# A diffusion-transformer layer: projections begin on half of the modulation, four units side by side, then four one by one, with nine unused products in TensorE's first pauses

## The chip, the cores and the metric

The kernel runs on one core of a Trainium2 chip. The metric is the device time of one execution in microseconds (us), the median of three runs: 2000.5 us, from 1999.81 to 2002.34. Engines are named as in the profile: PE is TensorE (matrix products and transposes), DVE is VectorE, ACT is ScalarE, POOL is GpSimd, SP is the engine that issues most DMAs. A difference of 0.2% (4 us) is about what a measurement of this kernel can tell from none.

## The reference, cut to what matters

One layer over 1024 latent tokens and 256 context tokens of width 1024. The change lies wholly in what comes first: the modulation (a silu of the conditioning vector, times a matrix), the modulated norm of the tokens, the combined input projection, and the rotary embedding.

```python
mod = jax.nn.silu(c) @ w_mod[l] + b_mod[l]
mod_c = jax.nn.silu(c_ctx) @ w_mod[l] + b_mod[l]
sh1, sc1, gt1, sh2, sc2, gt2 = jnp.split(mod[:, None, :], N_MOD, axis=-1)
csh1, csc1, cgt1, csh2, csc2, cgt2 = jnp.split(mod_c, N_MOD)
h = modulate(rmsnorm(x, g_pre_mix[l]), sh1, sc1)
hc = modulate(rmsnorm(ctx, g_pre_mix[l]), csh1, csc1)
dq, dk, dv, gq, gk, gv = project(h, w_in[l], q_norm_g[l], k_norm_g[l])
dqc, dkc, dvc, gqc, gkc, gvc = project(hc, w_in[l], q_norm_g[l], k_norm_g[l])
dq, dk = rope_2d(dq, ang_row, ang_col), rope_2d(dk, ang_row, ang_col)
mixed = mix_groups(dq, jnp.concatenate([dkc, dk], axis=1), jnp.concatenate([dvc, dv], axis=1), ...)
x = x + gt1 * rmsnorm(mixed @ w_out[l], g_post_mix[l])
y = moe(modulate(rmsnorm(x, g_pre_ffn[l]), sh2, sc2), ...)
x = x + gt2 * rmsnorm(y, g_post_ffn[l])
```

## The kernel before, in words

The program has three parts in a row: `front` (all up to the projected and rotated queries, keys and values), `attention`, and `tail` (output projection, routing, experts). Only `front` is changed. Each engine has its own list of instructions, written out by hand in the order in which it issues them; semaphores are the only ties between the lists, so an instruction that waits holds up all that stands behind it on its engine.

**Modulation.** Of the 12 column blocks of `w_mod` the first four (shift and scale of the first norm) are needed at once. Each is loaded as a slab of 2 MB (`w_mod_first`, SP's queue), multiplied by the two silu vectors (`mod_products`, L639: 16 passes on PE), copied to SBUF by DVE (`mod_part`, L511), and turned into per-partition columns by four small products (L671, `ps_spread`). When all four are through, DVE makes the shift and scale columns `mod_cols` (L586, L589).

**Tokens.** Ten tiles of 128 tokens are loaded, in the order 2 to 9, then 0 and 1 (`XORDER`; 0 and 1 are the context). For each, ACT sums the squares (`square`, L380), POOL takes the inverse root (L255, L258) and DVE scales the tile (`x_norm`, L500). The tiles form three groups: 2 to 5, 6 to 9, and 0 and 1. A "turn" (g, k) transposes the k-th 128 columns of a whole group on PE into one of two PSUM buffers (`t_h`, L650); ACT applies shift and scale and rounds to the high part `hT_high` (`h_high`, L400); DVE computes the same once more exactly into the single buffer `h_exact` (L528) and subtracts (`hT_low`, L530). Weights are split likewise (`w_high` L391 on ACT, `w_low` L518 on DVE).

**Projection.** `w_in` is cut into five chunks of columns; a unit is one chunk for one token tile: 8 steps k of three products (high times high, low times high, high times low), 24 products of 512 columns, summed in one of four PSUM banks (L689). Units 0 to 9 are the ten tiles of the first chunk (keys of the differential heads). Before, they run one after another; unit 0 is interleaved with the turns of its own group, units 2 and 3 with those of the second, 4 to 7 with those of the third. A finished unit is copied out by ACT (`out_chunk`, L429, which frees its bank), rotated by DVE (`rotary`, L570 to L578), transposed on PE two units later (`t_qk`, L659) and split and stored (`turned_high` L410, `turned_low` L537). The rest of the modulation (32 half slabs through `w_mod_later`) is interleaved from unit 8 on.

## Time and profile before

| | |
|---|---|
| median of three runs | 2000.5 us |
| the profiled execution, first to last instruction (span) | 1993.3 us |
| median less span (what lies around it) | 7.2 us |
| PE busy | 1849.7 us (93%) |
| DVE, ACT, POOL busy | 64%, 56%, 37% |
| granted TensorE clock, mean | 0.974 |

The trace gives the profiled execution's span and no time of its own around it; the 7.2 us are taken from the median. Times in a trace are from the span's start. Granted clock 1.00 is TensorE's level of 2.4 GHz, 0.50 the one of 1.2 GHz. A product of a matrix of full 32-bit floats appears as two passes.

### The profile page before, as it was taken

The numbers are of one execution on the slowest core, as the hardware profiler recorded it, in microseconds if no ns is written. First come the engines' busy times: TensorE is split into PE (matmuls) and PEld (weight loads), VectorE is DVE, ScalarE is ACT, GpSimd is POOL, SyncE is SP. The second block draws the span as 40 slices with busy tenths as digits, with TensorE's granted clock in tenths as the row PEclk, the third lists the DMA queues.
The fourth block names the chain that finished last, engine by engine and source line by source line (L and its number), as shares of the span: only waits on it lengthen the run. The fifth ranks groups of instructions, "written<-read, shape, count | busy, mean of one in ns | idle before, by whom it ended". The sixth has DMA issues, their size and how long they took to land.

```text
span 1993.3 us, 42261 instructions
## 1 busy us (share of the span) xinstructions
PE 1849.7 (93%) x12486; PEld 1018.4 (51%) x12487; DVE 1273.7 (64%) x2155; ACT 1109.9 (56%) x1520; POOL 740.3 (37%) x1115
## 2 busy tenths in 40 slices
PE   4899989798999999898988999999999999999995
PEld 1687767565666656576643343333343334344432
DVE  2854275455888855476444676776767677776666
ACT  2422121465666656532323677777777777777772
POOL 1101021221011111025443566656656665656652
PEclk8999999799999999999989999999999999999998
DMA  8365345435344232169535889799999899899975
GB/s 289 111 179 184 126 127 150 113 93 121 87 116 106 53 87 41 49 212 155 113 89 166 308 288 345 222 351 332 355 355 352 272 347 359 279 346 340 296 237 213
DMA packets 154071, 416.80 MB, mean 209 GB/s; under 512 B 22177, under 2 KB 77345, under 8 KB 129105
## 3 DMA queue, kind: packets, MB, share of 16 engines
q1 hardware_dynamic: 94466, 302.87, 43.3%
q0 software_dynamic: 49808, 95.89, 20.3%
q10 hardware_dynamic: 9712, 16.99, 2.7%
q8 instruction: 43, 0.70, 0.2%
q14 instruction: 42, 0.34, 0.1%
HBM read 351.50 MB, written 83.67 MB: 218 GB/s over the span
## 4 chain that ended last, share of the span: by engine, by line
DMA 25%; PE 20%; issue 5%; POOL 3%; DVE 3%; POOLq 1%; ACT 1%; DVEq 0%; SPq 0%; ACTq 0%
DMA y_scratch<-e_y,e_target_index 22%; PE ps_rg L2193 7%; PE ps_d L2209 3%; PE ps_y L2102 2%; PE ps_rg L2121 2%; PE ps_d L2140 1%; DMA gathered<-h_scratch,e_gather_index 1%; POOL e_weight L1568 1%; PE ps_d L2102 1%; PE ps_y L2177 1%; DMA x_in<-in_tokens 1%; PE ps_rg L2196 1%; DMA e_token<-slot_scratch,e_slot_row 1%; POOL gathered L1581 1%; PE ps_rg L2112 0%
## 5 line engine op out<-in xcount | busy, mean ns | idle before, releaser
L2193 PE MATMUL ps_rg<-weight_slabs,gatheredT 128*32 128x512 f32 x3456 | 509.5, 594 | 2.3 <-ACT weight_slabs L1703 1.0
L2196 PE MATMUL ps_rg<-w_experts_gate_up,gatheredT 128*32 (+1 forms) x1152 | 508.3, 594 | 0.0
L1963 DVE COPY weight_slabs<-w_experts_gate_up 128x1024 f32 x576 | 372.2, 707 | 43.2 <-PE ps_rg L2193 40.3
L1703 ACT ACTIVATE weight_slabs<-w_experts_gate_up 128x1024 f32 x288 | 304.5, 1058 | 69.9 <-PE ps_rg L2193 50.3
L1971 DVE COPY weight_slabs<-w_experts_down 128x1024 f32 x288 | 194.0, 716 | 152.1 <-PE ps_rg L2193 147.1
L2193 PEld LDWEIGHTS ps_rg<-weight_slabs,gatheredT 128*32 128x32 f32 x3456 | 139.7, 110 | 281.8 <-issue 254.9
L990 DVE TENSOR_REDUCE neg_max<-ps_scores 128x1 f32<-128x1280 f32 x128 | 190.1, 1489 | 133.2 <-PE ps_scores L1091 133.0
L2209 PE MATMUL ps_d<-weight_slabs,e_actT 128*32 128x512 f32 x1728 | 260.2, 592 | 2.2 <-ACT weight_slabs L1709 2.2
L2213 PE MATMUL ps_d<-w_experts_down,e_actT 128*32 x576 | 258.9, 592 | 0.0
L1596 POOL DMA_INDIRECT y_scratch<-e_y,e_target_index x72 | 133.4, 1853 | 134.8 <-DMA y_scratch<-e_y,e_target_index 99.4
L1709 ACT ACTIVATE weight_slabs<-w_experts_down 128x1024 f32 x144 | 152.3, 1058 | 54.7 <-PE ps_rg L2193 49.3
L948 ACT ACTIVATE probs<-ps_scores,neg_max 128x1280 f32<-128x1280 f32 x96 | 127.6, 1329 | 94.2 <-DVE neg_max L990 94.0
L1568 POOL COPY e_weight<-gathered 128x1 f32 (+3 forms) x288 | 145.4, 505 | 58.8 <-POOL e_weight L1568 57.9
L1105 PE MATMUL ps_scores<-ident,probs 128*128 128x128 f32 x960 | 144.8, 280 | 20.9 <-DVE probsT L1012 8.6
L689 PE MATMUL ps_chunk<-w_in_high,hT_high 128*128 128x512 f32 (+1 forms) x368 | 143.8, 391 | 12.5 <-DVE w_in_low L518 6.4
L2209 PEld LDWEIGHTS ps_d<-weight_slabs,e_actT 128*32 128x32 f32 x1728 | 73.3, 110 | 152.8 <-issue 139.2
L957 ACT ACTIVATE probsT<-ps_scores 128x512 f32<-128x512 f32 x184 | 109.3, 595 | 75.3 <-PE ps_scores L1105 73.1
L1105 PEld LDWEIGHTS ps_scores<-ident,probs 128*128 128x128 f32 x960 | 107.8, 142 | 83.6 <-ACT probsT L957 47.4
L689 PE MATMUL ps_chunk<-w_in_high,hT_low 128*128 128x512 f32 (+1 forms) x368 | 137.2, 373 | 0.0
L689 PE MATMUL ps_chunk<-w_in_low,hT_high 128*128 128x512 f32 (+1 forms) x368 | 137.1, 372 | 0.0
L2196 PEld LDWEIGHTS ps_rg<-w_experts_gate_up,gatheredT 128*32 128x32 f32 x1152 | 120.9, 110 | 10.9
L1555 POOL DMA_INDIRECT e_token<-slot_scratch,e_slot_row x76 | 93.6, 1231 | 67.1 <-POOL e_slot_row L1552 64.9
(327 smaller groups left out, 3101.8 us busy)
## 6 DMA issues: line engine op xcount, KB each, us to landing
w_experts_gate_up<-in_w_exp_gate SPq DMA_DIRECT2D x64, 1024.0 KB, 6.4
w_experts_gate_up<-in_w_exp_up SPq DMA_DIRECT2D x64, 1024.0 KB, 9.6
w_experts_down<-in_w_exp_down SPq DMA_DIRECT2D x64, 1024.0 KB, 10.6
w_mod_later<-in_w_mod ACTq DMA_DIRECT2D x32, 512.0 KB, 4.6
w_mod_first<-in_w_mod SPq DMA_DIRECT2D x4, 2048.0 KB, 16.0
w_in_raw<-in_w_in SPq DMA_DIRECT2D x32, 256.0 KB, 3.9
y_scratch<-in_k_zeros SPq DMA_DIRECT2D x16, 512.0 KB
values<-in_tokens SPq DMA_DIRECT2D x10, 512.0 KB, 11.9
```

The source lines that it names most:

```text
L689: last = nc.tensor.matmul(psC[:, n % 4, 0:w], H[:, k, tok], W[:, m % WR, 0:w], start=(k + i == 0), stop=(k == KD - 1 and i == 2))
L990: nc.vector.tensor_reduce(nm[:, n % 4:n % 4 + 1], S[:, span(u, r)], AX.X, ALU.max, negate=True).then_inc(s_m, 1)
L1105: last = nc.tensor.transpose(pT(u, kt)[:, j * P:(j + 1) * P], pr[:, u % 2, j, kt * P:(kt + 1) * P], ident[:])
L1568: nc.gpsimd.tensor_copy(wt[u][rows_q], xg[u][rows_q, ds(((e >> (6 * q)) & 63) + D, 1)]).then_inc(X["weight"], 1)
L1703: act.activation(slab[:, (v + j) % SLABS, 0].rearrange("p (a m) -> p a m", a=2), gate_up_part(ring_gu, gate_up_slot(w), j), ACT.Copy).then ...
L1709: act.activation(slab[:, (v + s) % SLABS, 0], down_row(down_slot(w), s), ACT.Copy).then_inc(X["cA"], 1)
L1963: last = nc.vector.tensor_copy(slab[:, (v + j) % SLABS, q - 1].rearrange("p (a m) -> p a m", a=2), gate_up_part(ring_gu, gate_up_slot(w), j))
L1971: last = nc.vector.tensor_copy(slab[:, (v + s) % SLABS, q - 1], down_row(down_slot(w), s))
L2193: last = nc.tensor.matmul(psR[tile(q)], xT[m][:, k, tile(q)], W, start=(k == 0), stop=(k == KD - 1))
L2196: last = nc.tensor.matmul(psR[tile(0)], xT[m][:, k, tile(0)], gate_up_chunk(ring_gu, slot, k), start=(k == 0), stop=(k == KD - 1))
L2209: last = nc.tensor.matmul(psD[tile(q), h], aT_e[:, s, tile(q)], slab[:, (v + s) % SLABS, q - 1, cols], start=(s == 0), stop=(s == 1))
L2213: last = nc.tensor.matmul(psD[tile(0), h], aT_e[:, s, tile(0)], down_row(slot, s, h * 512, 512), start=(s == 0), stop=(s == 1))
```

## The change

Three things are done in `front`.

1. The four slabs are taken in the order 0, 2, 1, 3 (shift and scale of the first 512 features, then of the second), and `columns` makes `mod_cols` in two halves. After the first two slabs, turns and products of steps 0 to 3 begin; slabs 2 and 3 are multiplied in between. SP loads only one token tile ahead of the second slab, and the last two slabs after the first four weight tiles. The slabs lie where `hT_high` and `hT_low` will be, so that each half is overwritten when its slabs are used. Token tiles 8 and 9 get room of their own (`x_in_last`, in the room of `w_mod_later`, whose first load then waits for the turns of the second group).
2. Units 0 to 3 run side by side: for each k the products of all four units, in four banks (`products`). Units 4 to 7 are then projected one by one, with the last turns of the second group inside unit 4 and those of the third inside units 5 to 7. The exact value is now computed by ACT (second activation in `h_high`), not DVE. The squares of the last two token tiles, the copies of units 0 to 3 and the rotations get new places in ACT's and DVE's lists.
3. `keep_busy` adds nine products of the identity with the first slab, into unit 3's bank, which is cleared later: one after slab 0, five after its columns, one after the second slab, two after its columns. PE waits for the identity and the six other small loads (`s_small`) ahead of slab 0, where it waited for them behind it.

PE's list from its start, before: four slabs (L639), each with its columns (L671), then the turns (L650) and unit 0's products, one unit at a time (L689).

```order
L639 MATMUL ps_mod<-w_mod_first,c_silu 2x512 x8
L671 MATMUL ps_spread<-part_choice,mod_part 128x2 x4
L639 MATMUL ps_mod<-w_mod_first,c_silu 2x512 x8
L671 MATMUL ps_spread<-part_choice,mod_part 128x2 x4
L639 MATMUL ps_mod<-w_mod_first,c_silu 2x512 x8
L671 MATMUL ps_spread<-part_choice,mod_part 128x2 x4
L639 MATMUL ps_mod<-w_mod_first,c_silu 2x512 x8
L671 MATMUL ps_spread<-part_choice,mod_part 128x2 x4
L650 MATMUL ps_turn<-ident,values 128x128 x8
L689 MATMUL ps_chunk<-w_in_high,hT_high 128x512
```

PE's list from its start, now (L712 the slabs, L748 the columns, L770 the unused products, L723 the turns, L761 the units' products):

```order
L712 MATMUL ps_mod<-w_mod_first,c_silu 2x512 x8
L770 MATMUL ps_chunk<-w_mod_first,ident 128x512
L748 MATMUL ps_spread<-part_choice,mod_part 128x2 x4
L770 MATMUL ps_chunk<-w_mod_first,ident 128x512 x5
L712 MATMUL ps_mod<-w_mod_first,c_silu 2x512 x8
L770 MATMUL ps_chunk<-w_mod_first,ident 128x512
L748 MATMUL ps_spread<-part_choice,mod_part 128x2 x4
L770 MATMUL ps_chunk<-w_mod_first,ident 128x512 x2
L723 MATMUL ps_turn<-ident,values 128x128 x8
L761 MATMUL ps_chunk<-w_in_high,hT_high 128x512
```

Two slabs with their columns moved from ahead of the first turns to behind the first products, and nine products came in ahead of the turns.

ACT's list around the squares of the last four token tiles, before (L380 the squares, L429 the copies of units, L400 the turns' high parts, L410 the transposed units' high parts):

```order
L391 ACTIVATE w_in_high<-w_in_raw 128x512
L380 ACTIVATE qk_rows,sum_squares<-values 128x1024 x4
L429 ACTIVATE qk_rows<-ps_chunk 128x512 x2
L400 ACTIVATE hT_high<-ps_turn,mod_cols 128x512 x4
L429 ACTIVATE qk_rows<-ps_chunk 128x512
L410 ACTIVATE turned_high<-ps_turn 128x512
```

ACT's list around the squares of the last two token tiles, now (L400 the squares, L453 the copies of units, L420 and L424 the two activations of a turn, L411 weights, L436 a transposed unit):

```order
L453 ACTIVATE qk_rows<-ps_chunk 128x512 x2
L420 ACTIVATE hT_high<-ps_turn,mod_cols 128x512
L424 ACTIVATE h_exact<-ps_turn,mod_cols 128x512
L420 ACTIVATE hT_high<-ps_turn,mod_cols 128x512
L424 ACTIVATE h_exact<-ps_turn,mod_cols 128x512
L420 ACTIVATE hT_high<-ps_turn,mod_cols 128x512
L424 ACTIVATE h_exact<-ps_turn,mod_cols 128x512
L461 DMA w_mod_later<-in_w_mod 128x2x512 x2
L453 ACTIVATE qk_rows<-ps_chunk 128x512 x2
L411 ACTIVATE w_in_high<-w_in_raw 128x256 x2
L400 ACTIVATE turned_high,sum_squares<-values 128x1024 x2
L436 ACTIVATE turned_high<-ps_turn 128x512
```

The squares of the last two tiles moved from ahead of the first unit's copy to behind the copies of the first four.

The diff, cut to what the prediction speaks of:

```diff
-    XSLOT = {t: s for s, t in enumerate((2, 3, 4, 5, 6, 7))}
-    XSLOT.update({8: 0, 9: 1, 0: 2, 1: 3})
+    XSLOT = {t: s for s, t in enumerate((2, 3, 4, 5, 6, 7, 8, 9))}
+    XSLOT.update({0: 0, 1: 1})
...
+    SLAB_OF = (0, 2, 1, 3)
+    SLAB_AT = (0, 2, 1, 3)
+    TOGETHER = 4
+
+    STEADY = 2 * TOGETHER
+
+    def turned_after(n):
+        late = {4: (0,), 5: (1,), 6: (2, 3), 7: (4, 5)}
+        return [m for m in late.get(n, (n - LAG,)) if m in turned]
+
+    def turns_within(n, k):
+        if n < 0:
+            first = ("h", 0, k + 2) if k < 6 else ("h", 1, 2 * k - 11)
+            return {0: (first,)} if k == 4 else {0: (first,), 2: (("h", 1, 2 * k - 10),)}
+        if n == 4:
+            return (("h", 1, 5 + (k + 1) // 2),) if k in (0, 2, 3) else ()
+        if 5 <= n < 8 and k in (1, 4, 7) and 3 * (n - 5) + k // 3 < KD:
+            return (("h", 2, 3 * (n - 5) + k // 3),)
+        return ()
...
-            wm = b.sb(early, "w_mod_first", [P, EARLY, KD, MC])
+            wm = b.sb(early, "w_mod_first", [P, EARLY, KD // 2 * KEYS])
...
+        xw = b.at("x_in_last", [P, 2, D], F32, zone)
...
-            for j in range(EARLY):
-                if j == EARLY - 1:
-                    for k in range(RAW):
-                        load_w(0, k)
-                sp.dma_start(wm[:, j], wmod[:, :, j * MC:(j + 1) * MC]).then_inc(s_slab[j], 16)
-                if j < EARLY - 1:
-                    load_x(XORDER[j])
-            for i in range(EARLY - 1, 6):
-                load_x(XORDER[i])
+            def load_slab(j):
+                sp.dma_start(slab(j), wmod[:, :, SLAB_OF[j] * MC:(SLAB_OF[j] + 1) * MC]).then_inc(s_slab[j], 16)
+
+            load_slab(0)
+            load_x(XORDER[0])
+            load_slab(1)
+            for t in XORDER[1:TOGETHER]:
+                load_x(t)
+            for k in range(RAW):
+                load_w(0, k)
+            load_slab(2)
+            load_slab(3)
             for k in range(RAW, KD):
                 load_w(0, k)
-            for t in XORDER[6:]:
+            for t in XORDER[TOGETHER:]:
...
-                if i == 0:
-                    act.wait_ge(s_cols, 1)
+                if g == 0 and k % (KD // 2) == 0:
+                    act.wait_ge(s_cols, 2 * k // KD + 1)
                 act.wait_ge(s_T, i + 1)
                 act.activation(hH[:, k, at:at + w], psT[:, i % 2, 0:w], ACT.Identity, bias=mcol[:, who, 0, k:k + 1],
+                               scale=mcol[:, who, 1, k:k + 1])
+                if i >= 1:
+                    act.wait_ge(s_Tl, max(j for j in h_turns if j < i) + 1)
+                act.activation(ht[:, 0:w], psT[:, i % 2, 0:w], ACT.Identity, bias=mcol[:, who, 0, k:k + 1],
                                scale=mcol[:, who, 1, k:k + 1]).then_inc(s_Th, 1)
...
-            for i in range(4):
+            for i in range(TOGETHER):
                 square(i)
             for k in range(RAW):
                 w_high(0, k)
-            h_high(0, 0)
-            h_high(0, 1)
-            square(4)
-            square(5)
-            for n in range(NU + LAG):
+                h_high(0, k)
+            for k in range(RAW, KD):
+                w_high(0, k)
+            for i in range(TOGETHER, KD):
+                square(i)
+            for k in range(RAW, KD):
+                for what in turns_within(-1, k).values():
+                    for _, g, j in what:
+                        if (g, j) == (0, KD - 2):
+                            h_high(0, 4)
+                            h_high(0, 5)
+                        h_high(g, j)
+            out_chunk(0)
+            out_chunk(1)
+            for j in (5, 6, 7):
+                h_high(1, j)
+            load_part(0)
+            load_part(1)
+            out_chunk(2)
+            out_chunk(3)
+            for n in range(TOGETHER, NU + LAG):
...
+                    if n == TOGETHER:
+                        square(KD)
+                        square(KD + 1)
+                    else:
+                        for k in range(KD):
+                            for _, g, j in turns_within(n, k):
+                                h_high(g, j)
+                    if n >= STEADY:
+                        out_chunk(n)
...
-                w, who = len(tiles) * P, int(g == 2)
-                dve.wait_ge(s_T, i + 1)
+                w = len(tiles) * P
                 dve.wait_ge(s_Th, i + 1)
-                if i >= 1:
-                    dve.wait_ge(s_Tl, i)
-                step(nc.vector.tensor_scalar(ht[:, 0:w], psT[:, i % 2, 0:w], mcol[:, who, 1, k:k + 1], mcol[:, who, 0, k:k + 1],
-                                             ALU.mult, ALU.add))
                 nc.vector.tensor_tensor(hL[:, k, at:at + w], ht[:, 0:w], hH[:, k, at:at + w].bitcast(F32), ALU.subtract).then_inc(s_Tl, 1)
...
+            mod_part(0)
+            x_norm(0)
+            mod_part(1)
+            x_norm(1)
+            columns(0)
+            x_norm(2)
+            x_norm(3)
             for k in range(RAW):
                 w_low(0, k)
-            h_low(0, 0)
-            h_low(0, 1)
+                h_low(0, k)
+            mod_part(2)
+            mod_part(3)
+            w_low(0, RAW)
+            w_low(0, RAW + 1)
+            columns(1)
+            w_low(0, RAW + 2)
+            w_low(0, RAW + 3)
+            h_low(0, 4)
             x_norm(4)
             x_norm(5)
-            for n in range(NU + LAG):
+            h_low(0, 5)
+            x_norm(6)
+            x_norm(7)
+            for k in range(RAW, KD):
+                for what in turns_within(-1, k).values():
+                    for _, g, j in what:
+                        h_low(g, j)
+            rotary(0)
+            for j in (5, 6, 7):
+                h_low(1, j)
+            rotary(1)
...
+                if n == 6:
+                    turned_low(2)
+                    rotary(4)
+                    turned_low(3)
+                    rotary(5)
+                elif n == 7:
+                    turned_low(4)
+                    rotary(6)
+                    turned_low(5)
+                    rotary(7)
+                else:
+                    for m in turned_after(n):
+                        turned_low(m)
+                    if n < STEADY:
+                        rotary(n - 2)
...
+            def mod_columns(j):
                 pe.wait_ge(s_silu, 2)
                 pe.wait_ge(s_cp, j + 1)
+                if j >= 2:
+                    pe.wait_ge(s_cols, 1)
                 for e in range(4):
-                    last = nc.tensor.matmul(psB[:, (4 * j + e) * 2:(4 * j + e) * 2 + 2], cp[:, e * P:(e + 1) * P], sel[:], start=True, stop=True)
+                    at = (4 * SLAB_OF[j] + e) * 2
+                    last = nc.tensor.matmul(psB[:, at:at + 2], cp[:, e * P:(e + 1) * P], sel[:], start=True, stop=True)
                 last.then_inc(s_mt, 1)
...
+            def products(n, k):
+                c, t = units[n]
+                w, m, tok = CH[c][1], c * KD + k, slice(t * P, (t + 1) * P)
+                if k == 0 and n >= 4:
+                    pe.wait_ge(s_che, n - 3)
+                if n == first_of[c]:
+                    pe.wait_ge(s_wl, m + 1)
+                if c == 0:
+                    pe.wait_ge(s_Tl, turn_no["h", group_of(t), k] + 1)
+                for i, (H, W) in enumerate(((hH, wH), (hL, wH), (hH, wL))):
+                    last = nc.tensor.matmul(psC[:, n % 4, 0:w], H[:, k, tok], W[:, m % WR, 0:w],
+                                            start=(k + i == 0), stop=(k == KD - 1 and i == 2))
+                if n == last_of[c] and k < KD - 1:
+                    last.then_inc(s_wf, 1)
+                if k == KD - 1:
+                    last.then_inc(s_ch, 1)
+
+            def keep_busy(n):
+                for _ in range(n):
+                    nc.tensor.matmul(psC[:, TOGETHER - 1], ident[:], slab(0)[:, 0], start=True, stop=True)
+
+            pe.wait_ge(s_silu, 1)
+            pe.wait_ge(s_small, 7 * 16)
+            mod_slab(0)
+            keep_busy(1)
+            mod_columns(0)
+            keep_busy(5)
+            mod_slab(1)
+            keep_busy(1)
+            mod_columns(1)
+            keep_busy(2)
             t_h(0, 0)
             t_h(0, 1)
-            for n in range(NU + LAG):
+            for k in range(4):
+                for n in range(TOGETHER):
+                    products(n, k)
+                    if (n, k) == (1, 2):
+                        mod_columns(2)
+                        mod_slab(3)
+                    if (n, k) == (0, 3):
+                        mod_columns(3)
+                t_h(0, k + 2)
+                if k == 1:
+                    mod_slab(2)
+            for k in range(4, KD):
+                for n in range(TOGETHER):
+                    products(n, k)
+                    for _, g, j in turns_within(-1, k).get(n, ()):
+                        t_h(g, j)
```

## Rows read from the trace of the kernel before

**Rows 1.** Windows of the opening: us, each engine's busy us, granted clock, DMA share, GB/s.

```profile
14.80:48.10 33.30, 18.88 (x104) 7.85 (x104) 11.20 (x24) 10.49 (x20) 6.16 (x13) 0.83 0.88 319
48.10:53.80 5.70, 5.17 (x15) 3.94 (x16) 4.96 (x8) 2.30 (x5) 0.74 (x2) 0.50 0.21 76
53.80:62.50 8.70, 6.21 (x31) 4.24 (x29) 7.57 (x11) 4.46 (x7) 0.00 (x0) 0.99 0.09 18
62.50:64.20 1.70, 0.00 (x0) 0.00 (x0) 1.63 (x3) 0.00 (x0) 0.00 (x0) 1.00 1.02 381
64.20:67.70 3.50, 3.48 (x8) 2.83 (x9) 0.75 (x1) 2.63 (x5) 1.45 (x4) 0.51 1.01 399
67.70:116.30 48.60, 46.37 (x236) 37.29 (x236) 40.12 (x84) 20.08 (x35) 3.78 (x8) 1.00 0.45 123
```

**Rows 2.** Timeline of PE, opening: start, length, line, operation, count [idle before, releaser].

```profile
14.84 3.59 PE L639 MATMUL ps_mod<-w_mod_first,c_silu 128*2 128x512 f32 x16 [14.84 <-DMA w_mod_first<-in_w_mod]
...
28.80 1.90 PE L639 MATMUL ps_mod<-w_mod_first,c_silu 128*2 128x512 f32 x16
...
37.72 3.19 PE L639 MATMUL ps_mod<-w_mod_first,c_silu 128*2 128x512 f32 x16 [3.09 <-DMA w_mod_first<-in_w_mod]
42.53 1.02 PE L671 MATMUL ps_spread<-part_choice,mod_part 128*128 128x2 f32 x8 [1.62 <-DVE mod_part L511]
...
48.18 0.76 PE L689 MATMUL ps_chunk<-w_in_high,hT_high 128*128 128x512 f32 x1 [3.15 <-DVE hT_low L530]
```

**Rows 3.** Timeline of PE, ACT and DVE, one k step of unit 0.

```profile
54.37 0.60 PE L650 MATMUL ps_turn<-ident,values 128*128 128x128 f32 x4
...
55.01 0.78 ACT L400 ACTIVATE hT_high<-ps_turn,mod_cols 128x512 fp32r<-128x512 f32 x1 [0.89 <-PE ps_turn L650]
...
55.88 0.81 DVE L528 TENSOR_SCALAR h_exact<-ps_turn,mod_cols 128x512 f32<-128x512 f32 x1
...
56.72 0.69 DVE L530 TENSOR_TENSOR hT_low<-h_exact,hT_high 128x512 fp32r<-128x512 f32 x1
...
57.56 0.47 PE L689 MATMUL ps_chunk<-w_in_high,hT_high 128*128 128x512 f32 x1 [0.82 <-DVE hT_low L530]
```

**Rows 4.** Timeline of PE: pace within unit 2, and unit 8's first product.

```profile
73.24 0.39 PE L689 MATMUL ps_chunk<-w_in_low,hT_high 128*128 128x512 f32 x1
73.47 0.60 PE L650 MATMUL ps_turn<-ident,values 128*128 128x128 f32 x4
73.83 0.48 PE L689 MATMUL ps_chunk<-w_in_high,hT_high 128*128 128x512 f32 x1
...
116.32 0.48 PE L689 MATMUL ps_chunk<-w_in_high,hT_high 128*128 128x512 f32 x1
```

**Rows 5.** Timeline of PE, attention's first products.

```profile
355.31 4.18 PE L1091 MATMUL ps_scores<-k_first,q_first 128*128 128x512 f32 x10 [5.69 <-PEq L160]
```

**Rows 6.** Timeline of DVE and ACT: small loads, second tile, columns made.

```profile
16.67 0.17 DVE L488 TENSOR_REDUCE part_choice<-ident 128x2 f32<-128x8 f32 x1 [7.16 <-DMA values<-in_lambda_k]
...
22.88 1.06 ACT L380 ACTIVATE qk_rows<-values 128x1024 f32<-128x1024 f32 x1 [3.78 <-DMA values<-in_tokens]
...
43.88 0.17 DVE L589 SCALAR_TENSOR_TENSOR mod_cols<-mod_cols,gain_cols 128x16 f32<-128x16 f32 x1
```

**Rows 7.** Timeline of PE: one full-width 32-bit product, two passes.

```profile
143.43 1.02 PE L705 MATMUL ps_spread<-mod_part,part_spread 128*128 128x512 f32 x2
```

**Rows 8.** Timelines of ACT and DVE: a square, its scaling, a rotation, two weight splits.

```profile
65.69 1.06 ACT L380 ACTIVATE qk_rows<-values 128x1024 f32<-128x1024 f32 x1 [0.18 <-DMA values<-in_tokens]
...
67.90 0.76 DVE L500 TENSOR_SCALAR values<-values,sum_squares 128x1024 f32<-128x1024 f32 x1 [0.71 <-POOL sum_squares L258]
...
73.90 0.69 DVE L570 TENSOR_TENSOR rope_a<-qk_rows,rope_table 128x512 f32<-128x512 f32 x1
...
75.44 0.69 DVE L578 TENSOR_TENSOR rope_a<-rope_a,rope_b 128x512 f32<-128x512 f32 x1
...
91.38 0.72 ACT L391 ACTIVATE w_in_high<-w_in_raw 128x256 fp32r<-128x256 f32 x2
```

146 lines of the change are left out of this document (57 added, 89 removed).

## The prediction

> **What bounds the kernel now.** PE is busy 93% of the span, so time is to be had where it idles or runs at its lower level. I first read the windows of the opening, for PE's busy time and granted clock [rows 1]: from 14.8 to 48.1 us PE works 18.88 of 33.3 us; two stretches behind that run at 0.50; from 67.7 to 116.3 it is busy 46.37 of 48.6 us at 1.00, so nothing is left there. Then PE's own timeline [rows 2]: nothing before the first slab lands (14.84), the fourth slab is waited for (37.72, 3.09 us idle on a DMA), its columns run at 42.53, and the first product of the projection at 48.18. Third, one k step of unit 0 [rows 3]: turn 54.37, high part 55.01, exact value 55.88, low part 56.72, product 57.56, a chain of 3.19 us for three products. Last, PE's steady pace [rows 4]: a product every 0.23 us, a turn of four tiles 0.36 us. Unit 8 begins at 116.32 [rows 4]; from there PE's list is the same in both kernels, and its later waits are for things that follow from PE's own progress (the longest, 5.69 us, at attention's start [rows 5]). So I take what unit 8 gains as what the end gains.
>
> **The change, step by step** (milestones are those of the new kernel, worked out; times beside a group of rows are those of before).
>
> *Loads.* From the landing that let a square begin at 22.88 [rows 6] to the fourth slab at 37.72 [rows 2], 5.77 MB came in 14.84 us: 0.39 MB per us in SP's order. Now only 0.5 MB stand ahead of the second slab: it lands at 14.84 + 2.62/0.39 = 21.6, the next three tiles by 25.6, four weight tiles by 28.3, slabs 2 and 3 by 34 and 39, or 1.3 later as POOL's 0.5 MB rotary table falls among them. PE wants those two at about 43 and 47, so they cost nothing; each us beyond that would count in full.
>
> *Opening.* The new wait for the small loads ends at 16.67 (they let DVE begin then [rows 6]), so the first slab starts 1.8 us late: 16.7 to 20.3 at the lower level (3.59 us [rows 2]; the column of granted clock has no record so early, but the same 16 passes take 1.90 at 28.80). An unused product's price is that of the full-width 32-bit product of before: two passes, 1.02 us together [rows 7], of which the last 0.16 overlap what follows (a product lasts 0.39 and steps by 0.23 [rows 4]), so 0.86 in a row, and about 1.7 at the lower level. PE now works without a pause from 16.7. Before, the level rose after 3.5 us of dense products (64.2 to 67.7) and after 5.7 us of loose ones (48.1 to 53.8) [rows 1]; so here between 20.2 and 22.4. I take the later: one unused product to 22.0, columns to 23.1, five unused to 27.4, second slab 1.9 to 29.3, one unused to 30.2 (beside DVE's copy), columns from 30.2. From their start to DVE's finished columns is 1.5 us (42.53 [rows 2] to 43.88 and 0.17 [rows 6]), and DVE then scales two tiles (0.76 each [rows 8]); the last two unused products lie beside that. First turn at 33.2 (32.3 if the level rises at 20.2; 43.0 if it stays low: 16.7 + 3.6 + 1.7 + 1.9 + 8.5 + 3.6 + 1.7 + 1.9 + 3.4). The chain turn to product keeps its length, as ACT's second activation (0.78) takes the place of DVE's 0.84 [rows 3]: first product at 33.2 + 3.1 = 36.3, against 48.18.
>
> *Units 0 to 3 side by side.* A step now holds 12 products, 2.8 us, and a turn: about the 3.1 us of the chain, which runs two turns ahead, so PE is the bound. PE has 96 products (22.3), 11 turns (4.0), two slabs at 1.85 and two sets of columns at 0.9 (5.5), and about 1.0 of waiting where step 4 needs the second half of the columns: 32.8 us, to 69.1. ACT's squares of tiles 6 to 9 lie beside this; they end about when those columns are ready, so 1 us more on them would show.
>
> *Handing over.* Unit 4 needs unit 0's bank. ACT copies that behind both activations of the last turn that PE issued (from 68.15: 0.64 + 1.56 + 0.6 for the copy, an estimate from the 0.78 of a high part of that size), so unit 4 starts at 71.1, 2.0 us idle. Its turn (1,5) comes one step in (71.8) and its low part 3.0 later (74.8, by the links of [rows 3]); turn (1,7) waits for that buffer, ACT takes both activations of (1,6) first, then those of (1,7) (to 77.3), and the low part of (1,7) is ready at 78.1. Unit 4 ends at 79.0, and its first transposes at 79.3.
>
> *Unit 5.* This is where a new wait stands. The first turn of the third group needs tiles 0 and 1 scaled. On ACT their squares are queued behind the copy of unit 3, that waits for rotary(1), and that stands on DVE behind the low part of (1,7): 78.1 + 2.23 (73.90 to 75.44 and its 0.69) = 80.4. Copy 0.5, two half-width weight splits 0.65, the two squares 1.3 apart, and from the second square's start 3.0 to the end of the scaling (65.69 to 67.90 and its 0.76) [rows 8]: 86.0. PE is there after two steps, at 80.7: 5.3 us idle. Before, those squares stood ahead of the first unit's copy, with nothing waiting for them.
>
> *Units 5 to 7.* ACT's copy of each waits for a rotation, and the third group's activations (1.1 us a turn, an estimate: half as wide) are queued behind that copy: copy of unit 4 behind rotary(2) at 88.8, so the low part of (2,1) at 92.1 and unit 6 at 93.0. Unit 6 is 6.0 us of PE, and its three pending turns, queued behind the copy of unit 5 and rotary(3), hold unit 7 to 102.4. Unit 7 ends at 108.4; a wait of 0.4 and two sets of transposes later, unit 8 starts at 109.5. Gain 116.3 - 109.5 = 6.8.
>
> *The level after the pauses.* PE pauses 2.4 us between the first turns and the first product. Before, the pause 62.5 to 64.2 was followed by 3.5 us at 0.51, in which 8 products ran instead of 15: 1.6 us. The loose stretch 53.8 to 62.5, PE busy 6.21 of 8.7 us, kept 0.99 [rows 1]. Ends 0 and 1.6; the pause here is longer but has turns ahead of it and dense work behind: I take 0.8. The pause at unit 4 stands between dense stretches and I take nothing (end: 1.7, as its chain of turns starts late). After the 5.3 us the level surely falls, but the 4 us chain on ACT covers it.
>
> Sum: 6.8 - 0.8 = 6.0 us. The profiled span 1993.3 becomes 1987.3; with the 7.2 us between that span and the median, 1994.5.
>
> In the common loop the level could also be lost step by step. Unit 0 waited for a turn in every step, fell to 0.50 at first, but kept 0.99 from 53.8 to 62.5 with PE busy 71% [rows 1]; a step of the new loop is fuller, so the sum has no term for it. The Trainium skill ("TensorE: Matmul & The Clock Gate", section "HAM oscillation — how this bites in real kernels") has a rule that speaks against the change: run through all contraction steps of one row tile before waiting, since a step shorter than its wait lets the clock fall in every step. The change puts each step over four tiles. The trace agrees with it for 48.1 to 53.8 and not for 53.8 to 62.5; its result is the last rival.
>
> **The rivals.**
> - *No stall in unit 5.* If the chain to the scaled tiles is 5 us shorter than I have it, the gain is up to 12.1: 1988.4. For it: PE's own work allows that. Against: each link is a row, and units 5 to 7 are bound by ACT in any case.
> - *The level falls twice.* 1.6 after the first turns and 1.7 at unit 4: 6.8 - 3.3 = 3.5, 1997.0, no measurable change. For it: the fall behind the 1.7 us pause at 62.5. Against: 53.8 to 62.5.
> - *The gain isn't carried.* Attention starts when its first loads land, not when PE is free [rows 5]; if those hang on something that doesn't move, 2000.5. Against: these loads wait for the last units' stores, which move with PE.
> - *The level stays low (the slower side).* Its place is the opening: PE might not reach the upper level before the first turns. Then the first turn stands at 43.0, 9.8 late, the loop starts with 5.7 us at the lower level (13 products instead of 24: 2.5), and unit 4's pause costs 1.7: 14.0 less the 6.8 gained, 7.2 slower: 2007.7. It decides from the point where the five unused products take 8.5 us and not 4.3. For it: the first slab ran low in full, and 48.1 to 53.8. Against: no pause in this stretch before it is over, and the rise after 3.5 us at 64.2.
> - *The level falls in every step of the common loop.* If the 12 products end before the next low part each time, 96 products take 0.43 and not 0.23 (8 in 3.48 us, 64.2 to 67.7 [rows 1]): 19 us, 2013. For it: step and chain are both near 3.1 us. Against: the chain runs two turns ahead, and 53.8 to 62.5.
>
> **How the numbers follow.** My forecast has 0.62, its own range 1991.5 to 1997.5; no stall 0.08; two falls 0.12; not carried 0.08; level stays low 0.07; falls in every step 0.03. What this kernel's measurement can tell from no change is about 0.2%, 4 us: faster is below 1996.5, slower above 2004.5. A tenth of the forecast's own chance lies above 1996.5, so faster 0.56 + 0.08 = 0.64, the same 0.06 + 0.12 + 0.08 = 0.26, slower 0.10. The range, 1989.5 to 2001.5, takes in the forecast, both ends of the unknown clock prices, the uncarried gain and most of the first rival, and leaves out the two with the low level.
>
> **What would show it.** First slab on PE at 16.7, not 14.8; the five unused products 0.86 us each; first turn near 33, first product near 36; slabs 2 and 3 not waited for; unit 4's first product about 2 us after unit 3's last, idle on ACT; the turn of tiles 0 and 1 in unit 5 after about 5 us idle on DVE's scaling; unit 8 near 109.5, and the same lead at attention's start. Wrong would be: unused products at 1.7, a wait for a slab's DMA, waits in the steps of the common loop, or a lead at unit 8 that is gone later.

## The result, and the profile after

The changed kernel takes 1989.2 us (median of 11 runs, 1981.2 to 1996.7), the kernel before 2000.2 beside it (11 runs): ratio 0.9945, 95% interval 0.9929 to 0.9962, or 11.0 us less, 7.6 to 14.2. A second series gave 0.9953 (0.9930 to 0.9976). The forecast was 6.0 us less, 1994.5, in a range that begins at 1989.5: the direction was right, the forecast gain too small, and the time lies 0.3 us below the range.

The profiled execution of after took 1992.9 us with a span of 1991.2. In every run of either kernel whose span is listed, 1.7 to 1.9 us lie around the span. So the execution profiled before, with its span of 1993.3, was a quick one of about 1995 us, and the "7.2 us between that span and the median" are mostly spread between executions. The total of a single execution therefore says little here; where a given instruction stands in the trace says much more.

The opening of the changed kernel (after) on PE's timeline (start, length, operation, count, [idle time before it, what ended that]) answers to [rows 2]:

```profile
15.89 3.59 PE L712 MATMUL ps_mod<-w_mod_first,c_silu 128*2 128x512 f32 x16 [15.89 <-DMA values<-in_lambda_k]
19.41 1.96 PE L770 MATMUL ps_chunk<-w_mod_first,ident 128*128 128x512 f32 x2
21.20 0.95 PE L748 MATMUL ps_spread<-part_choice,mod_part 128*128 128x2 f32 x8
22.01 4.54 PE L770 MATMUL ps_chunk<-w_mod_first,ident 128*128 128x512 f32 x10
26.48 1.90 PE L712 MATMUL ps_mod<-w_mod_first,c_silu 128*2 128x512 f32 x16
28.31 1.13 PE L770 MATMUL ps_chunk<-w_mod_first,ident 128*128 128x512 f32 x2
29.28 1.02 PE L748 MATMUL ps_spread<-part_choice,mod_part 128*128 128x2 f32 x8
30.17 1.96 PE L770 MATMUL ps_chunk<-w_mod_first,ident 128*128 128x512 f32 x4
32.16 1.09 PE L723 MATMUL ps_turn<-ident,values 128*128 128x128 f32 x8
...
35.23 0.47 PE L761 MATMUL ps_chunk<-w_in_high,hT_high 128*128 128x512 f32 x1 [1.98 <-DVE hT_low L566]
35.54 0.39 PE L761 MATMUL ps_chunk<-w_in_high,hT_low 128*128 128x512 f32 x1
```

The slab at 15.89 is at the lower level (3.59), the one at 26.48 at the upper (1.90): the level rises between. Behind the pause of 1.98 us the first products still take 0.39. Three windows show it again: the pause, the loop that units 0 to 3 share (the common loop), and the stretch behind unit 5's wait, where the level is the lower one. They give the busy us of PE, PEld, DVE, ACT and POOL, the granted clock, DMA share and GB/s, and answer to [rows 1]:

```profile
32.10:35.20 3.10, 1.12 (x9) 0.86 (x8) 1.41 (x4) 2.28 (x4) 0.00 (x0) 1.00 1.03 311
35.20:68.90 33.70, 33.03 (x188) 24.82 (x188) 15.88 (x27) 23.65 (x37) 3.42 (x8) 1.00 0.49 177
85.10:89.40 4.30, 4.28 (x11) 3.34 (x12) 2.63 (x8) 1.51 (x3) 1.06 (x2) 0.50 0.83 235
```

PE's waits from the common loop on, with unit 8's start (108.40, before 116.32 [rows 4]) and attention's (346.70, before 355.31 [rows 5]):

```profile
54.63 0.47 PE L761 MATMUL ps_chunk<-w_in_high,hT_high 128*128 128x512 f32 x1 [0.64 <-DVE hT_low L566]
...
70.37 0.51 PE L761 MATMUL ps_chunk<-w_in_high,hT_high 128*128 128x512 f32 x1 [1.32 <-ACT qk_rows L453]
77.41 0.50 PE L761 MATMUL ps_chunk<-w_in_high,hT_high 128*128 128x512 f32 x1 [0.57 <-DVE hT_low L566]
85.12 0.66 PE L723 MATMUL ps_turn<-ident,values 128*128 128x128 f32 x2 [4.91 <-DVE values L541]
99.66 0.66 PE L732 MATMUL ps_turn<-ident,rope_a 128*128 128x128 f32 x4 [0.62 <-DVE hT_low L566]
100.72 0.66 PE L732 MATMUL ps_turn<-ident,rope_a 128*128 128x128 f32 x4 [0.40 <-DVE hT_low L566]
...
108.40 0.48 PE L761 MATMUL ps_chunk<-w_in_high,hT_high 128*128 128x512 f32 x1
...
346.70 4.18 PE L1200 MATMUL ps_scores<-k_first,q_first 128*128 128x512 f32 x10 [5.68 <-PEq L173]
```

So attention starts 8.6 us earlier, but these two profiled executions end only 2.1 us apart. The rest goes behind attention's start. In `tail` PE waits here (waited for, us in total, times, longest), first in after, then in before:

```profile
PE ps_y L2211 <- DVE x_row L1929: 10.2, 1, 10.2
PE ps_rg L2328 <- DVE e_gate L2090: 9.4, 3, 5.1
...
PE ps_y L2286 <- DMA gathered<-h_scratch,e_gather_index: 0.9, 1, 0.9
```

```profile
PE ps_y L2177 <- DMA gathered<-h_scratch,e_gather_index: 8.7, 8, 3.1
...
PE ps_y L2102 <- DVE x_row L1820: 2.0, 1, 2.0
...
PE ps_rg L2219 <- DVE e_gate L1981: 1.5, 1, 1.5
```

Two waits are longer in after and one is shorter. Whether the change makes them is a question for the experiments.

### The profile page after: what moved, and what is told of

Same layout as the page of the kernel before. It is cut to its first block, busy times and chain, and to the rows that moved or that the text cites. A ratio compares the mean times of both kernels' runs of the same rounds, so it can differ in the third digit from the quotient of the medians.

```text
span 1991.2 us, 42276 instructions
## 1 busy us (share of the span) xinstructions
PE 1851.5 (93%) x12504; PEld 989.3 (50%) x12505; DVE 1262.8 (63%) x2134; ACT 1125.0 (56%) x1544; POOL 760.6 (38%) x1115
## 4 chain that ended last, share of the span: by engine, by line
DMA 22%; PE 18%; issue 6%; POOL 6%; DVE 3%; SPq 2%; POOLq 2%; ACT 1%; DVEq 0%; ACTq 0%
DMA w_experts_gate_up<-in_w_exp_up 11%; DMA y_scratch<-e_y,e_target_index 9%; PE ps_rg L2302 6%; PE ps_d L2318 3%; PE ps_y L2211 3%; POOL e_weight L1677 2%; PE ps_rg L2230 2%; PE ps_d L2249 1%; DMA x_in<-in_tokens 1%; SPq L1466 1%; POOL gathered L1690 1%; PE ps_y L2286 1%; POOL e_token L1664 1%; POOL e_target_ring L1687 1%; PE ps_d L2211 1%
## 5 line engine op out<-in xcount | busy, mean ns | idle before, releaser
L2072 DVE COPY weight_slabs<-w_experts_gate_up 128x1024 f32 x576 | 379.1, 720 | 64.2 <-PE ps_rg L2302 42.4
L1705 POOL DMA_INDIRECT y_scratch<-e_y,e_target_index x72 | 139.4, 1936 | 117.4 <-DMA y_scratch<-e_y,e_target_index 57.2
L761 PE MATMUL ps_chunk<-w_in_high,hT_high 128*128 128x512 f32 (+1 forms) x368 | 142.6, 388 | 9.2 <-DVE w_in_low L559 4.7
L761 PE MATMUL ps_chunk<-w_in_low,hT_high 128*128 128x512 f32 (+1 forms) x368 | 136.6, 371 | 0.0
L761 PE MATMUL ps_chunk<-w_in_high,hT_low 128*128 128x512 f32 (+1 forms) x368 | 136.5, 371 | 0.0
L1664 POOL DMA_INDIRECT e_token<-slot_scratch,e_slot_row x76 | 88.7, 1167 | 67.1 <-POOL e_slot_row L1661 64.9
```

Source lines behind the costliest of these rows:

```text
L761: last = nc.tensor.matmul(psC[:, n % 4, 0:w], H[:, k, tok], W[:, m % WR, 0:w], start=(k + i == 0), stop=(k == KD - 1 and i == 2))
L2072: last = nc.vector.tensor_copy(slab[:, (v + j) % SLABS, q - 1].rearrange("p (a m) -> p a m", a=2), gate_up_part(ring_gu, gate_up_slot(w), j))
```

## The experiments

The theory is that the gain is made ahead of the first product and kept to the end, and that the forecast mis-sized parts of the opening and of the clock. Three rivals stand against it: the unused products only cost time; another part of the change brings the gain; some of the gain comes from behind attention's start.

**Is the front's gain the whole gain?** First, the front is made late by about as much as it gained:

```diff
-            keep_busy(2)
+            keep_busy(12)
             t_h(0, 0)
```

> The changed kernel with twelve unused products in place of two ahead of the first turns, so that its front is late by what it gained and nothing else differs. At 0.89 us each the first product stands 8.9 us later (44.1), and, with the waits behind it as they were, unit 8 near 117.2 and attention's first product near 355.3, where it stood in the kernel before. Theory (what attention gains the end gains, and nothing behind differs): the time is that of the kernel before, ratio 1.000 within its interval, some 1998 to 2001 us. Rival (part of the gain of 11 us, some 2 to 6 us, comes from behind attention's start): 1993 to 1997 us, ratio 0.997 to 0.998. Of the level: the last unused products end right before the first turns as in the changed kernel, so the first products run at the upper level if continuous work ahead of the pause is what holds it, at 0.63 instead of 0.39 us if it is chance.

Measured: unit 8 at 115.75, attention at 354.38, 0.9 us earlier than before; ratio 0.9999 (0.9974 to 1.0024). PE's timeline of this kernel has the twelve unused products, the pause with the level kept behind it, and attention's start:

```profile
29.90 10.55 PE L770 MATMUL ps_chunk<-w_mod_first,ident 128*128 128x512 f32 x24
...
43.30 0.47 PE L761 MATMUL ps_chunk<-w_in_high,hT_high 128*128 128x512 f32 x1 [1.98 <-DVE hT_low L566]
43.61 0.39 PE L761 MATMUL ps_chunk<-w_in_high,hT_low 128*128 128x512 f32 x1
...
354.38 4.18 PE L1200 MATMUL ps_scores<-k_first,q_first 128*128 128x512 f32 x10 [5.67 <-PEq L173]
```

With the lead taken away the gain is gone, to within the interval's 5 us either way. A remainder of 2 us behind attention can't be excluded in this run, one of 6 can.

The changed kernel once more, unaltered:

> The changed kernel once more, unaltered, for a second trace. Theory (the 10.2 us that TensorE waited for x_row near 911 to 931, and the 9.4 us of waits for e_gate, differ from run to run): the front repeats to about 1 us (unit 8 at 107.5 to 109, attention at 346 to 347.5), the level holds over the pause ahead of the first product, and the wait for x_row is below 4 us; ratio to before again 0.993 to 0.997. Rival (the change itself makes that wait, by what starts earlier): x_row again near 10 us. Rival on the level: it falls this time, first products 0.63, which would make its price a matter of chance between 0 and 1.8 us.

Measured: first slab 15.49, first turn 31.66, first product 34.73 (0.39 again), unit 8 at 107.68, attention at 346.21; ratio 0.9953. PE's waits in the second trace, in the columns above:

```profile
PE ps_rg L2328 <- DVE e_gate L2090: 9.9, 3, 5.5
...
PE ps_y L2211 <- DVE x_row L1929: 5.3, 1, 5.3
```

The front repeats to 0.8 us. The wait for x_row halves, though not to below 4 as expected. Over the traces of these experiments it costs from under 1 to 10.2 us, 2.0 in before: this is spread. For e_gate that isn't shown: it takes 1.5 us in the one trace of before and in one kernel with the changed front, and 5.9 to 12.4 in the eleven other traces. In sum these waits don't speak against the change: from attention's start to the end of the span it is 1638.0 us in before, 1644.5 and 1640.1 in the two traces of after, and 1623.6 to 1642.9 in the other ten.

**What brings the lead?** One part is undone: all four slabs stand ahead of the first turn again. The loads on SP's queue and DVE's copies are put into the order that this needs; PE's part of the edit is shown.

```diff
             mod_columns(1)
+            mod_slab(2)
+            mod_columns(2)
+            mod_slab(3)
+            mod_columns(3)
             keep_busy(2)
...
-                    if (n, k) == (1, 2):
-                        mod_columns(2)
-                        mod_slab(3)
-                    if (n, k) == (0, 3):
-                        mod_columns(3)
...
-                if k == 1:
-                    mod_slab(2)
```

> The changed kernel with one part undone: all four slabs of the modulation and all columns stand ahead of the first turn, in the order of loads of the kernel before; units 0 to 3 side by side, units 4 to 7 one by one and the unused products stay. Theory (beginning on half of the modulation is what brings the earlier start): fourth slab near 37.8 as before, first turn near 42.5 to 43.5, first product near 46, that is 10.8 us later than in the changed kernel; the common loop loses its two slabs and columns (5.5 us of TensorE work), so unit 4 starts about 5.3 us later than there (75.7), and unit 8 near 113.7, attention near 352: slower than the changed kernel by 5 us, faster than the kernel before by 3. Rival (the order of the units is what brings the time, and early starting is hidden by later waits): unit 8 within 2 us of 108.4.

Measured: first product at 48.24 (before 48.18 [rows 2]), but unit 8 at 125.10 and attention at 363.80, 8.5 us later than before; ratio 1.0014 (0.9990 to 1.0037). Of the 11 us by which I missed unit 8, 2.2 stand ahead of the first product (48.24, expected near 46) and 8.4 between it and unit 4 (38.1 us, expected 29.7). In that loop PE waits once, and ACT's rows show why (four weight splits, the first, second and last of four squares, the next high part):

```profile
68.62 0.76 PE L762 MATMUL ps_chunk<-w_in_high,hT_high 128*128 128x512 f32 x1 [5.76 <-DVE hT_low L567]
...
57.84 2.18 ACT L412 ACTIVATE w_in_high<-w_in_raw 128x512 fp32r<-128x512 f32 x4
60.40 1.06 ACT L401 ACTIVATE turned_high<-values 128x1024 f32<-128x1024 f32 x1 [0.38 <-DMA values<-in_tokens]
...
62.74 1.06 ACT L401 ACTIVATE turned_high<-values 128x1024 f32<-128x1024 f32 x1 [1.19 <-DMA values<-in_tokens]
...
65.27 1.06 ACT L401 ACTIVATE turned_high<-x_in_last 128x1024 f32<-128x1024 f32 x1
...
66.33 0.76 ACT L421 ACTIVATE hT_high<-ps_turn,mod_cols 128x512 fp32r<-128x512 f32 x1
```

Two squares began late, behind loads (0.38 and 1.19 us), so the loads were moved:

```diff
+            for t in XORDER[TOGETHER:KD]:
+                load_x(t)
             for k in range(RAW, KD):
                 load_w(0, k)
-            for t in XORDER[TOGETHER:]:
+            for t in XORDER[KD:]:
                 load_x(t)
```

> The kernel with all four slabs ahead of the first turn, with one more edit: tiles 6 to 9 are loaded ahead of the projection's weight tiles 4 to 7 and not behind them. In the run without that edit the common loop stood 5.8 us idle at 62.9 to 68.6 for a low part, because ScalarE's squares of those tiles waited for loads that stand in SP's order behind weights that wait for VectorE. Theory (that order of loads, not the four slabs, made the stall, and the rest of it is the 10.8 us of late start less the 5.5 us of slabs and columns that no longer stand in the loop): first product again near 48.2, no wait above 1 us in the common loop, unit 4 near 76.5 to 78, unit 8 near 114.5 to 116, attention 353 to 354.5. Rival (the squares stand in the way on ScalarE however early their tiles are there): a wait of 3 us or more stays, unit 8 behind 118.

Measured: first product at 51.49 (the last slab lands at 38.3 and the rest of the opening runs low), the wait still 4.10, unit 8 at 124.35, attention at 362.64; a single run of 2001.2 us, from which no ratio is taken. The rival holds for the most part: four splits and four squares, some 7 us of ACT, stand between two high parts, and moving the loads takes away only 1.7 of the 5.8 us. In the changed kernel PE works on two slabs and their columns meanwhile (at 41.79, 45.11, 45.99 and 50.45), and only 0.64 is left to see. So with ACT's list as it stands, "four units side by side" pays only with half of the modulation inside it, and the two parts aren't priced apart here. Another order of ACT's list was not tried.

**The unused products and the level.** All nine removed:

```diff
-            keep_busy(1)
             mod_columns(0)
-            keep_busy(5)
             mod_slab(1)
-            keep_busy(1)
             mod_columns(1)
-            keep_busy(2)
             t_h(0, 0)
```

> The changed kernel without any of its nine unused products (what they compute is used nowhere). Theory (they hold TensorE at work until its level rises, and pay for themselves): the second slab starts when it lands, near 22, and runs at the lower level (3.6 us), the columns too; first turn near 29 and first product near 32, against 32.16 and 35.23 of the changed kernel, but the first products of the common loop run at the lower level for 3.5 to 5.7 us, which gives 1.6 to 2.5 us back: unit 8 between 107 and 108 (108.40 in the changed kernel), attention's first product 345 to 346.5 (346.70). Rival A (the level rises just as early without them, they only cost time): no product of the loop at the lower level, unit 8 near 105.3, attention near 343.5. Rival B (the level is lost for the whole of the common loop): products 0.43 apart, first turn near 29 but unit 8 at 115 or later.

Measured: ratio 0.9924 (0.9897 to 0.9951), unit 8 at 109.21, attention at 350.38. PE's timeline of this kernel, from the first turns:

```profile
29.89 1.97 PE L723 MATMUL ps_turn<-ident,values 128*128 128x128 f32 x8 [2.32 <-DVE values L541]
33.42 0.76 PE L761 MATMUL ps_chunk<-w_in_high,hT_high 128*128 128x512 f32 x1 [1.56 <-DVE hT_low L566]
33.99 0.63 PE L761 MATMUL ps_chunk<-w_in_high,hT_low 128*128 128x512 f32 x1
```

The first product comes 1.8 us earlier than in after, but at the lower level, which lasts 5.3 us. Both rivals fall. The first slab starts anywhere from 14.8 to 15.9 us in these traces; to take that out I count from its start to unit 4's. That is 55.6 us here, 54.5 and 54.1 in the two traces of after, and 53.5 and 54.1 in two of a kernel below that is the same up to there. So at unit 4 the nine products earn 1.1 to 2.1 us net, no more. Attention's late start has another place: PE waits 1.76 us for a low part of weights at 167.81 (0.68 in after, at 166.63), products run at 0.63 behind it, and from unit 8 to attention it is 241.2 us (238.3 in after). The timed runs show neither loss: the ratio is no worse than after's.

Two in place of five ahead of the second slab:

```diff
-            keep_busy(5)
+            keep_busy(2)
```

> The changed kernel with two unused products in place of the five that stand ahead of the second slab. Theory (a product in a row costs 0.89 us, the level is up before them, and nothing else stands close behind): the second slab starts 2.67 us earlier, near 23.8, if it has landed by then (I put the landing near 21.6); first turn near 29.5, first product near 32.6, level up throughout, unit 8 near 105.7, attention near 344.0, so some 2.7 us less than the changed kernel in all. Rival A (the second slab lands later than 23.8, and TensorE waits for it): first turn 30 to 32. Rival B (tiles are the bound: the first turn wants four tiles scaled): first turn near 30 to 31 with a wait on VectorE's scaling. Rival C (the level falls): products 0.43 apart at the loop's start, gain under 1 us.

Measured: first turn 28.45, first product 31.52, unit 8 at 106.07, attention at 345.32; ratio 0.9921 (0.9893 to 0.9948). PE's timeline of this kernel, with the first unused product and the first projected ones:

```profile
18.60 1.13 PE L770 MATMUL ps_chunk<-w_mod_first,ident 128*128 128x512 f32 x2
...
31.52 0.47 PE L761 MATMUL ps_chunk<-w_in_high,hT_high 128*128 128x512 f32 x1 [1.98 <-DVE hT_low L566]
31.83 0.54 PE L761 MATMUL ps_chunk<-w_in_high,hT_low 128*128 128x512 f32 x1
32.17 0.63 PE L761 MATMUL ps_chunk<-w_in_low,hT_high 128*128 128x512 f32 x1
```

The same pause of 1.98 us, but here the level falls behind it: nine products take 3.64 us (31.52 to 35.16) instead of 2.1 at 0.23 each, so 1.5 us are lost in the way of rival C. From first slab to unit 4 it is 53.2, against 53.5 to 54.5 in the four traces with five unused products: 0.3 to 1.3 better, not 2.67. Two unused products put into that pause test whether the pause makes the level fall:

```diff
             t_h(0, 1)
+            for _ in range(2):
+                nc.tensor.matmul(psC[:, TOGETHER - 1], ident[:], xtile(XORDER[0])[:, 0:512], start=True, stop=True)
```

> The changed kernel with two unused products instead of five ahead of the second slab, as in the run of that name, and two more unused products behind the first two turns, in the pause of 2.0 us that stands ahead of the first product. Theory (with two unused products the level fell because of that pause; work in it holds the level): first turn 28.4 to 29.4, no idle time above 0.3 us ahead of the first product, which stands where it stood (31.5 to 32.5), all products at 0.39 us; unit 4 some 51.3 us behind the first slab's start (53.2 without the bridge, 54.1 to 54.5 in the changed kernel), unit 8 near 104 to 105. Rival (the level falls because too little work stood ahead of the pause, whatever fills it): first products at 0.63 again, unit 4 at 53 us behind the first slab. Rival (the added products end late and hold the first product up): the first product 0.3 to 0.9 later, the rest as in the theory.

Measured, on PE's timeline: the unused product behind the first slab, the two new ones, the first projected ones, and the wait in the loop.

```profile
19.13 1.99 PE L770 MATMUL ps_chunk<-w_mod_first,ident 128*128 128x512 f32 x2
...
30.62 1.88 PE L785 MATMUL ps_chunk<-values,ident 128*128 128x512 f32 x4
32.76 0.47 PE L761 MATMUL ps_chunk<-w_in_high,hT_high 128*128 128x512 f32 x1 [0.26 <-DVE hT_low L566]
33.07 0.40 PE L761 MATMUL ps_chunk<-w_in_high,hT_low 128*128 128x512 f32 x1
...
52.65 0.47 PE L761 MATMUL ps_chunk<-w_in_high,hT_high 128*128 128x512 f32 x1 [1.11 <-DVE hT_low L566]
```

With work in the pause the level holds. (The two products also are more work ahead of the first product; this run can't tell the two apart.) From the first product to unit 4 it is 35.7 us, against 37.0 without them, though the wait behind the squares is 1.11 and not 0.92: 1.3 of the 1.5 us come back. But the first product stands 17.2 us behind the first slab, against 16.2, for in this trace the first unused product still ran low (1.99, against 1.13). So unit 4 comes 52.8 us behind the first slab, as early as in the kernel below that has two unused products and no others in the pause (52.8). Unit 8 at 107.26 and attention at 346.76 are no better than after (units 4 to 8 take 38.9 us here and 38.0 there); ratio 0.9928 (0.9894 to 0.9961).

**Unit 5's wait.** The squares of tiles 0 and 1 are put ahead of the copies of units 2 and 3:

```diff
             load_part(1)
+            square(KD)
+            square(KD + 1)
             out_chunk(2)
             out_chunk(3)
...
-                    if n == TOGETHER:
-                        square(KD)
-                        square(KD + 1)
-                    else:
+                    if n > TOGETHER:
```

> The changed kernel with ScalarE's squares of tiles 0 and 1 ahead of its copies of units 2 and 3 instead of behind them. Theory (unit 5's wait of 4.9 us stands because the squares queue behind the copy of unit 3, which waits for rotary(1)): squares near 76.9 and 78.1, second scaling ends near 81, the turn of tiles 0 and 1 near 81 with about 1 us idle; the copy of unit 4, which waits for rotary(2), comes 2.7 us earlier too, so unit 8 stands 2.5 to 3.6 us earlier, at 104.8 to 105.9, and attention near 343.5. Rival (units 5 to 7 are bound by ScalarE's copies behind the rotations anyway, so the wait of 4.9 us covers other waiting): the turn is earlier but waits of the same length appear in units 5 to 7, unit 8 at 107.5 or later.

Measured: the turn of tiles 0 and 1 waits 2.61 instead of 4.91, unit 8 at 103.56, attention at 341.99 (346.70 in after): 4.7 us earlier. About 1 us of that is ahead of unit 4, where the edit does nothing: the first unused product took 1.14 us here and the loop's wait was 0.19. From unit 4 to unit 8, where the edit acts, it is 34.3 us, against 38.0 and 38.1 in the two traces of after. Ratio 0.9915 (0.9889 to 0.9942). The rival falls. The timeline of this kernel on PE, ACT (the second square) and DVE:

```profile
81.75 0.41 PE L722 MATMUL ps_turn<-ident,values 128*128 128x128 f32 x2 [2.61 <-DVE values L540]
...
77.06 1.06 ACT L400 ACTIVATE turned_high<-values 128x1024 f32<-128x1024 f32 x1
...
79.51 0.76 DVE L558 TENSOR_TENSOR w_in_low<-w_in_raw,w_in_high 128x256 fp32r<-128x256 f32 x2 [1.09 <-ACT w_in_high L411]
80.19 1.41 DVE L540 TENSOR_SCALAR values<-values,sum_squares 128x1024 f32<-128x1024 f32 x2
```

What is late next is DVE: the scaling stands behind two low parts of weights, and these wait for splits that stand behind copies on ACT. I had expected 1 us idle because I left that link out. The same kernel once more, for the spread:

> The kernel with the squares of tiles 0 and 1 ahead once more, unaltered, for a second trace and a narrower interval. Theory (what stands behind attention's start differs by chance, and only the front's 4.7 us are real): unit 8 at 103 to 104.3, attention at 341.5 to 343, ratio 0.991 to 0.9945. Rival (the front's gain grows behind it, as the span of 1965.6 us of the first trace looks): ratio below 0.990.

Measured: unit 8 at 104.52, attention at 342.39, 35.3 us from unit 4 to unit 8; ratio 0.9918 (0.9889 to 0.9947). So the edit itself is worth 2.7 to 3.9 us.

The squares moved further, ahead of the two loads too, with two unused products for five:

> The changed kernel with the squares of tiles 0 and 1 ahead of the copies of units 2 and 3 and also of the loads of the next modulation part that ScalarE issues there (0.92 us), and with two unused products in place of five ahead of the second slab. Theory (both gains add, since one is ahead of the common loop and the other behind it): first turn near 28.5 to 29.5, the wait in unit 5 1.5 to 2.0 us (4.9 in the changed kernel, 2.6 with the squares ahead alone), unit 8 at 99 to 101.5 (the spread is the first products at the lower or the upper level), attention near 337.5 to 340, the time 15 to 19 us below the kernel before, ratio 0.990 to 0.993. Rival (something that does not move with TensorE, the loads of tiles 0 and 1 or the weights, takes over): a wait on a DMA in units 4 to 8, unit 8 at 103 or later.

Measured: unit 5's wait is 2.54, not 1.5 to 2.0, since DVE's order sets it, and the first products take 0.63 again, as in the other kernel with two. Unit 8 stands at 102.88, attention at 343.34; ratio 0.9931 (0.9907 to 0.9955). The gains don't add up as expected; no wait for a DMA stands in units 4 to 8, as the rival would have it.

Then all of it together (the squares ahead, two unused products for five, two in the pause), with the scaling ahead of the low parts; the new part of the edit:

```diff
             rotary(1)
+            x_norm(KD)
+            x_norm(KD + 1)
```

> All that helped together: two unused products ahead of the second slab, two in the pause, ScalarE's squares of tiles 0 and 1 ahead of the copies of units 2 and 3, and VectorE's scaling of those tiles ahead of its two half-width low parts of weights (in the run with the squares ahead and two unused products these low parts ran at 78.82, behind a copy, and the scaling only at 79.50, though POOL was done at 78.47). Theory: the wait in unit 5 is 0.5 to 1.3 us, unit 8 at 98.5 to 100.5, attention near 337 to 339, 17 to 20 us below the kernel before, ratio 0.990 to 0.9915. Rival (units 5 to 7 are bound by the rotations, and a shorter wait in unit 5 lengthens those behind it): the waits at the transposes of units 6 and 7 grow by what the wait in unit 5 loses, unit 8 at 101 or later.

Measured: unit 5's wait is 1.29, as expected, but the wait in the loop is now 1.60, unit 8 stands at 102.30 and attention at 344.60; ratio 0.9916 (0.9886 to 0.9946). PE's waits in unit 5:

```profile
79.79 0.41 PE L721 MATMUL ps_turn<-ident,values 128*128 128x128 f32 x2 [1.29 <-DVE values L540]
...
85.17 0.44 PE L721 MATMUL ps_turn<-ident,values 128*128 128x128 f32 x2 [0.61 <-DVE hT_low L565]
```

The wait in unit 5 is 1.3 us shorter than with the squares ahead alone, and about half of that is lost in the new wait of 0.61: from unit 4 to unit 8 it is 33.6 us, against 34.3 and 35.3 in that kernel's two traces. Unit 8 stands behind 101, as the rival has it, but the waits at the transposes, which the rival says would grow, do not (0.62, 0.50, 0.42 and 0.21, against 0.62, 0.46, 0.46 and 0.16). From unit 8 to attention it is 242.3 us, against 238.3: at 161.60 PE waits 1.79 us for a low part of weights, and the products behind it run at 0.63.

The squares ahead alone are the best version that two series bear out: 0.992 of the kernel before. The intervals still touch those of the changed kernel; what sets the two apart is attention's start, 3.8 to 4.7 us earlier in its traces, and most of that (2.7 to 3.9) stands where the edit acts.

## Why the prediction missed

In the main the mechanism was right, and terms of its sum were mis-sized. Two steps failed: the opening, forecast 1.1 us too long, and the level after the pauses, priced at 0.8 us where the trace shows no loss. What lies behind unit 8 was put at nothing and measured 0.7, no more than that stretch spreads by. In the table, unit 8's forecast stands without the 0.8.

| | predicted | after | second trace |
|---|---|---|---|
| first slab | 16.7 | 15.89 | 15.49 |
| first turn | 33.2 | 32.16 | 31.66 |
| first product | 36.3 | 35.23 | 34.73 |
| unit 4 | 71.1 | 70.37 | 69.54 |
| unit 5's wait | 5.3 | 4.91 | 4.90 |
| unit 8 | 109.5 | 108.40 | 107.68 |
| attention's lead | 6.0 | 8.6 | 9.1 |

- *Loads, common loop, handing over, units 5 to 7.* Slabs 2 and 3 were not waited for, as forecast, and unit 5's new wait was found ahead of the run from ACT's queue, with nearly its size. From first product to unit 8 it was 73.2 us in the forecast, 73.17 and 72.95 in the traces; that this agrees so closely is partly luck. PE's work in the loop took 33.2 and 33.3 us where 31.8 were forecast, and the two waits there were shorter than forecast: 0.64 and 0.20 for 1.0 in the loop, 1.32 for 2.0 at the handing over.
- *Opening.* Mis-sized: "ends at 16.67" took the landing of the small loads from the trace before [rows 6], whose loads stand in another order; they had landed by 15.89 and 15.49. Whether the order is the reason isn't shown. "I take the later" for the level's rise cost another 0.3. Together the first product came 1.1 and 1.6 us earlier than forecast. In the first trace with the squares ahead the level rose earlier still, and the opening was another 0.7 us shorter.
- *The level after the pauses.* Failed: "I take 0.8" was a middle between 0 and 1.6, and the changed kernel lost nothing. Both ends occur, each in its own kernel: 0 with half of the modulation and five unused products ahead of the second slab (five traces), 1.5 us with two of them and nothing in the pause (two traces). A mean of two outcomes was a value that none of the runs shows.
- *"What unit 8 gains as what the end gains."* Between kernels with the changed front it holds. In the first series of experiments attention starts 18.5 us later with four slabs than with two unused products, and the median is 17.3 us longer; the delay moved attention by 8.2 us and the median by 7.2 against after beside it. From unit 8 to attention after is 0.5 to 0.7 us shorter (239.0 before, 238.3 and 238.5), which I had at zero; leaving out the three traces with a long wait and a lower level at 140 to 172 us, that stretch spreads from 237.9 to 239.5.
- *Open: the comparison with before.* Eleven times a kernel with the changed front was timed beside before, and in ten of them the gain in time is larger than attention's lead over the one trace of before: by 4 us in the mean of all eleven, and in two clearly beyond the interval. Without unused products attention leads by 4.9 us and the time is 15.2 us less (9.8 to 20.6); with four slabs it lags by 8.5 and the time is 2.8 us more (from 2.0 less to 7.4 more). Either that one trace began attention earlier than before usually does, or something behind attention adds a few us. With a single trace of before this stays open, and the delayed kernel alone doesn't show it.
- *Sum.* 1.1 + 0.8 + 0.7 are the 2.6 us by which attention's lead of 8.6 passes the forecast 6.0. The remaining 2.4 of the 11.0 have no place in the trace; they lie inside the interval, and belong to what is open in the point above. In the second series the forecast 6.0 itself lies inside the interval, 4.8 to 14.0 us.
- *The range.* Its low end allowed for one rival and for no error in the links of the opening, nor for the spread of medians. The measured 1989.2 lies near the 1988.4 of the rival "No stall in unit 5", but by accident: the stall was there.
- *The last two rivals.* The level rose in the opening and stayed at 1.00 from 35.2 to 68.9, PE busy 33.03 of 33.7 us. By the rule of the Trainium skill ("TensorE: Matmul & The Clock Gate", section "HAM oscillation — how this bites in real kernels") the level would fall in each step that is shorter than its wait. Here the longest wait in the loop was 0.64 us, against 2.8 us of products in a step, and the trace shows no fall.
